# Rotations of q and k spread over units 5 to 14, and ScalarE's exponentials ahead of its weight copy, in a two-layer mixing encoder on one core

## The chip, the cores and the metric

The kernel runs on one core of one Trainium2 chip. The metric is the device time of one execution in microseconds. The core's engines are TensorE (PE, with its weight loads as PEld), VectorE (DVE), ScalarE (ACT), GpSimd (POOL) and the DMA queue of SyncE (SP).

## What is computed

Two layers over x of 256 tokens by 1024 channels, float32. The part of a layer that matters here is its beginning:

```
h  = rms_norm(x, norm_mix[l])
z  = h @ w_in[l]
qa, ka, va, qb, kb, vb, uc, gz = split(z)
qa, ka = axial rotary of rms_norm per head           # 8 and 2 heads of 64
ya = softmax(qa ka^T / 8) va @ w_branch_a            # grouped-query attention
qb, kb = 1-D rotary of rms_norm per head             # 12 heads each
yb = three dilated windows over qb, kb, vb, mixed by their softmax denominators, @ w_branch_b
yc = pooled(uc) @ w_branch_c
gates = sigmoid(gz + b_gate)
x  = x + (gates_a*ya + gates_b*yb + gates_c*yc) @ w_out
x  = x + SwiGLU(rms_norm(x, norm_ffn))
```

## The kernel before

The semaphores and the order of every engine are written out by hand. The weights of a layer come as 68 units of 1 MB (128 partitions by 2048 numbers); "unit t" or "step t" below is one of them. SyncE loads unit t+4 into a ring of four buffers when TensorE is done with unit t. float32 products are made of three products of a rounded type: a weight w is split into `w_hi`, a rounded copy that **ScalarE** makes (line 546), and `w_lo = w_raw - w_hi`, which **VectorE** makes (line 695) when the copy is done. The activations are split in the same way. A unit is 24 TensorE matmuls of 512 columns: for each half of the tokens (m = 0, 1) eight with `w_hi` (lines 976, 978) and four with `w_lo` (line 987). Units 0 to 25 are the columns of w_in, in 13 chunks z0 to z12 of two units each. From z5 on all chunks use the same two PSUM banks, bank 0 for m = 0 and bank 1 for m = 1, so the first matmul of an even unit waits until the chunk before has been read out of bank 0 (`wait_free`).

Each engine runs the same loop over t. At step t, before the change:

- TensorE: the transposes of `turns_before(t)`; the scores of an attention pair at odd t from 11 to 25 (`scores`; lines 1077 and 1086); `values` of the pair before at odd t from 13 on (line 1110); the unit's 24 matmuls, with the transposes of `turns_within(t)` between its halves.
- ScalarE: the copies of `turns_before(t)`; its `split` of unit t+2; at odd t from 11 to 25 the exponentials of the pair (`softmax_exp`, lines 583, 585, 591); the copies of `turns_within(t)`; at odd t up to 13 the reading out of a z chunk (lines 661, 662).
- VectorE: the row maxima of the pair (`row_max`, lines 808, 813); its `split` of unit t+2; the pair's normalisation (`norm_probs`, lines 827, 831); low parts of transposed tiles (line 734); the normalisation of what was rotated at t-1 (`norm_rotated`, line 802); the rotations of step t (`rotate`, lines 770 to 794); at odd t from 15 to 25 the reading out of a gate chunk (line 922), m = 0 and then m = 1.

There are 16 softmax tiles in 8 pairs. The normalised tiles of pair p (step t = 11 + 2p) are transposed by TensorE ahead of unit t+1: `("probs", 2p)`, four transposes, and `("probs", 2p+1)`, four more, each behind a wait for its own tile (`probs_ready`). Pairs 0 to 3 are branch A, pairs 4 to 7 branch B.

A row of `REGIONS` is a group of heads; its last entry names the steps at which `rotate` runs for m = 0 and m = 1. `("qk", i)` in the two turn tables are transposes of rotated heads (4 transposes for two tiles of 128 columns). All transposes take banks 6 and 7 by turns, and ScalarE's copy sets a bank free.

The order that VectorE follows at step t is in these lines:

```python
if p is not None:
    row_max(lay, 2 * p); row_max(lay, 2 * p + 1)
...
for j in splits_at(t):
    split(lay, j)
if p is not None:
    norm_probs(lay, 2 * p); norm_probs(lay, 2 * p + 1)
```

Of the kernel before, what the change touches and what calls it, by code (L numbers as in the profile page):

```python
# [26 lines left out]
HD = 64  # L27
# [29 lines left out]
QK_A_Q, QK_A_K, QK_B_Q, QK_B_K = 0, 512, 640, 1408  # L57
# [15 lines left out]
REGIONS = [  # L73
    ("a_q", QK_A_Q, 8, 0, 0, 0, (2, 3)),
    ("a_k", QK_A_K, 2, 8, 1, 1, (4, 4)),
    ("b_q0", QK_B_Q, 4, 10, 2, 1, (5, 5)),
    ("b_q1", QK_B_Q + 4 * HD, 8, 14, 2, 2, (6, 7)),
    ("b_k0", QK_B_K, 8, 22, 3, 3, (8, 9)),
    ("b_k1", QK_B_K + 8 * HD, 4, 30, 3, 4, (10, 11)),
]  # L80
HEADS = 34
TURNED = len(REGIONS) * MT
# [11 lines left out]


TURNS_BEFORE = {
    6: [("qk", 0)], 7: [("qk", 2)], 14: [("qk", 6)],
    32: [("merged", 2), ("merged", 3)],
    U_DOWN + 7: [("mix_x", 0), ("mix_x", 1)],
}  # L100

TURNS_WITHIN = {
    0: [("mix_x", 2), ("mix_x", 3)], 6: [("qk", 1)],
    10: [("qk", 3)], 11: [("qk", 4)], 12: [("qk", 5)], 14: [("qk", 7)], 15: [("qk", 8)],
    16: [("pool", 0), ("o", 0)], 18: [("pool", 1)], 19: [("o", 1)], 20: [("mixed", 0)], 22: [("mixed", 1)],
    23: [("o", 2)], 27: [("o", 3)], 30: [("merged", 0), ("merged", 1)],
    U_OUT + 3: [("ffn_x", 0), ("ffn_x", 1)], U_FFN: [("ffn_x", 2), ("ffn_x", 3)],
# [8 lines left out]
def pair_at(t, late):  # L116

    p, odd = divmod(t - PAIR_UNIT - late, 2)
    return p if 0 <= p < PAIRS and not odd else None


def turns_before(t):
    out = []
    p = pair_at(t, 1)
    if p is not None:
        out += [("probs", 2 * p), ("probs", 2 * p + 1)]
    out += TURNS_BEFORE.get(t, [])
    i, odd = divmod(t - U_FFN - 5, 2)
    if 0 <= i < FC and not odd:
        out.append(("hidden", i))  # L130
    return out


def turns_within(t):
    return TURNS_WITHIN.get(t, [])
# [67 lines left out]
def splits_at(t, ahead=2):  # L203

    if t < 2:
        return {2: ([1], [2, 3]), 3: ([1, 2], [3])}[ahead][t]
    return [t + 2] if t + 2 < UNITS else []


def build(nc, x, stream, params, b_gate, eye, angles, pooling, mask, out):  # L210
# [3 lines left out]
    with ExitStack() as ctx:  # L214
# [117 lines left out]
        def B(name):  # L332
            return bank[USE[name][0]]
# [14 lines left out]
        def wait_emptied(eng, lay, name):  # L348

            b, k = USE[name]  # L350
            eng.wait_ge(bank_free[b], lay * USES[b] + (k + 2 + EARLY[b]))
# [5 lines left out]
        def free(ins, name):  # L357
            ins.then_inc(bank_free[USE[name][0]], 1)
# [170 lines left out]
        def _(act):  # L529
# [14 lines left out]
            def split(lay, j):  # L544
                act.wait_ge(unit_landed[j % RING], lay * (16 * UNITS // RING) + 16 * (j // RING + 1))
                nc.scalar.activation(w_hi[:, j % RING, :, :].rearrange("p k n -> p (k n)"),  # L546
                                     w_raw[:, j % RING, :, :].rearrange("p k n -> p (k n)"),
                                     ACT.Copy).then_inc(unit_hi, 1)
# [29 lines left out]
            def softmax_exp(lay, i):  # L578

                if i < 8:  # L580
                    act.wait_ge(max_ready, lay * 8 + (i + 1))
                    m, h = i // 4, 4 * (i % 2) + 2 * (i // 2 % 2)
                    nc.scalar.activation(probs[:, i % 2, 0:SEQ], B(("s", i))[:, 0:SEQ], ACT.Exp,
                                         bias=neg_max[:, 2 * i:2 * i + 1], accum_out=den[:, m, h:h + 1])
                    last = nc.scalar.activation(probs[:, i % 2, SEQ:NC], B(("s", i))[:, SEQ:NC], ACT.Exp,
                                                bias=neg_max[:, 2 * i + 1:2 * i + 2],
                                                accum_out=den[:, m, h + 1:h + 2])
                else:
                    m, s = (i - 8) // 4, i % 4
                    wait_emptied(act, lay, ("s", i))  # L590
                    nc.scalar.activation(probs[:, i % 2, :], probs[:, i % 2, :], ACT.Exp, scale=-1.0,
                                         bias=neg_max[:, 2 * i:2 * i + 1],
                                         accum_out=den[:, m, 8 + s:9 + s]).then_inc(exp_done, 1)
                    return
                free(last, ("s", i))
# [12 lines left out]
            for lay in range(DEPTH):  # L608
                for t in range(UNITS):
                    for name in turns_before(t):  # L610
                        turn(lay, name)
                    if t == 0:
                        split_first(lay)
                        if lay == 0:
                            turn(BEFORE, ("mix_x", 1))
                            for name in turns_within(t):
                                turn(lay, name)
                    for j in splits_at(t, ahead=3):
                        split(lay, j)
                    p = pair_at(t, 0)  # L620
                    if p is not None:
                        softmax_exp(lay, 2 * p)
                        softmax_exp(lay, 2 * p + 1)
                    if t in (25, 26):
                        n = t - 25
                        for m in range(MT):

                            wait_emptied(act, lay, (f"z{Z_CHUNKS - 2 + n}", m))
                            nc.scalar.activation(gate_v3[:, m, :, n, :], gate_v3[:, m, :, n, :],
                                                 ACT.Sigmoid).then_inc(gate_done, 1)  # L630
                    if t or lay:
                        for name in turns_within(t):
                            turn(lay, name)
                    if t == 0:
                        for half in range(2):
                            for m in range(MT):

                                b = X_BANKS[half] + m
                                act.wait_ge(bank_free[b], lay * USES[b] + 1)
                                if half == 1:  # L640
                                    act.wait_ge(x1_loaded, 16)
                                x_squares(lay, m, half)
                    if t % 2 == 1 and t // 2 <= POOL_CHUNK:
                        c = t // 2
                        if c == 0:
                            act.wait_ge(x_norm, lay * 2 + 1)
                        if c == 4:
                            act.wait_ge(mask_ready, 1)
                        for m in range(MT):
                            wait_full(act, lay, (f"z{c}", m))  # L650
                            for off, w, to, at in Z_PIECES[c]:
                                dst = (zqk if to == "qk" else zvu)[:, m, at:at + w]
                                src = B((f"z{c}", m))[:, off:off + w]
                                if c == 0:
                                    dst = dst.rearrange("p (j g d) -> p g j d", g=2, d=HD)
                                    src = src.rearrange("p (g j d) -> p g j d", g=2, d=HD)
                                if to == "qk":
                                    square = squares[:, m, at:at + w]
                                    if c == 0:
                                        square = square.rearrange("p (j g d) -> p g j d", g=2, d=HD)  # L660
                                    nc.scalar.activation(square, src, ACT.Square, scale=rstd[:, 0, m:m + 1])
                                last = nc.scalar.activation(dst, src, ACT.Copy,  # L662
                                                            scale=rstd[:, 0, m:m + 1])
                            free(last, (f"z{c}", m))
                    if t in (U_OUT + 3, U_FFN):
                        half = t - U_OUT - 3
                        for m in range(MT):
                            wait_emptied(act, lay, (f"W{half}", m))
                            x_squares(lay, m, half)
                    i, odd = divmod(t - U_FFN, 2)  # L670
                    if 0 <= i < FC and odd:
                        if i == 0:
                            act.wait_ge(x_norm, lay * 2 + 2)
                        for m in range(MT):
                            wait_full(act, lay, (f"f{i}", m))
                            nc.scalar.activation(sg[:, i % 2, m, :], B((f"f{i}", m))[:, 0:256], ACT.Sigmoid,  # L676
                                                 scale=rstd[:, 1, m:m + 1]).then_inc(sig_done, 1)
# [609 lines left out]
```

## Time and profile before

| | |
|---|---|
| median of 3 runs | 838.54 us (838.47 to 838.91) |
| the profiled execution | 838.81 us |
| its span | 837.0 us, 10043 instructions |
| TensorE matmuls busy | 830.0 us (99%), x4012 |
| TensorE weight loads busy | 679.0 us (81%) |
| VectorE busy | 562.2 us (67%) |
| ScalarE busy | 422.8 us (51%) |
| GpSimd busy | 178.0 us (21%) |
| DMA | 157.38 MB, mean 188 GB/s |

Span is from the first to the last instruction of the profiled execution; its own time has 1.8 us around it. Busy times are sums over the span. A matmul's end is modelled, so that neighbours overlap: the distance between two starts is what a matmul costs.

### The profile page before, as it was taken

To read this page: it belongs to the slowest core of one execution; us is meant where nothing else is said; L and a number is where in the kernel's file an instruction comes from. 1 tells how busy PE (TensorE), PEld (TensorE's weight loads), DVE (VectorE), ACT (ScalarE), POOL (GpSimd) and SP (SyncE) were. 2 spreads that over 40 slices of the span, in tenths; PEclk is the share of its full clock that TensorE was granted. 3 is DMA by queue.
4 is the path that set the end of the run, shared out by engine and by line. 5 is a ranking of instruction groups with operands and counts; after the bars stand their busy time and mean duration, and the time that the engine had idled before them with its cause. 6 is when DMAs were issued, how large, how long until landed. Compare 5 with 4: busy or idle time off the path is not lost.

```text
span 837.0 us, 10043 instructions
## 1 busy us (share of the span) xinstructions
PE 830.0 (99%) x4012; PEld 679.0 (81%) x4012; DVE 562.2 (67%) x688; ACT 422.8 (51%) x505; POOL 178.0 (21%) x174
## 2 busy tenths in 40 slices
PE   8999999999999999999999999999999999999998
PEld 7888778888888888888888877878888888888886
DVE  5998565666875766655379985566586766666552
ACT  6766544464454454443456574553833554544430
POOL 1443000000024444430024320000000443444200
PEclk9999999999999999999999999999999999999999
DMA  9745344435457676775455442443455577767651
GB/s 349 280 163 191 121 152 165 150 134 193 157 196 221 199 221 220 227 236 211 168 189 201 175 170 108 176 153 127 155 195 174 197 226 213 214 209 224 208 202 49
DMA packets 46350, 157.38 MB, mean 188 GB/s; under 512 B 26048, under 2 KB 26208, under 8 KB 28896
## 3 DMA queue, kind: packets, MB, share of 16 engines
q1 hardware_dynamic: 44384, 150.48, 53.3%
q0 software_dynamic: 1632, 6.18, 2.1%
q8 instruction: 32, 0.52, 0.2%
q10 hardware_dynamic: 288, 0.08, 0.0%
q14 instruction: 14, 0.11, 0.0%
HBM read 149.91 MB, written 1.05 MB: 180 GB/s over the span
## 4 chain that ended last, share of the span: by engine, by line
PE 97%; DVE 1%; ACT 1%; DMA 1%; issue 0%; SPq 0%
PE bank L976 30%; PE bank L987 29%; PE bank L978 29%; PE bank L1009 4%; PE bank L1110 2%; PE bank L1086 1%; PE bank L1077 1%; PE bank L1050 1%; DMA x_sb<-in_x_dram 1%; PE bank L1056 0%; DVE w_lo L695 0%; DVE w_lo L701 0%; ACT w_hi L546 0%; ACT zvu L662 0%; DVE scratch L719 0%; ACT aT_hi L556 0%
## 5 line engine op out<-in xcount | busy, mean ns | idle before, releaser
L695 DVE TENSOR_TENSOR w_lo<-w_raw,w_hi 128x2048 fp32r<-128x2048 f32 x134 | 309.7, 2313 | 125.3 <-ACT w_hi L546 125.0
L976 PE MATMUL bank<-w_hi,aT_hi 128*128 128x512 f32 x832 | 330.7, 397 | 0.3 <-issue 0.2
L978 PE MATMUL bank<-w_hi,aT_lo 128*128 128x512 f32 x832 | 324.5, 390 | 0.0
L546 ACT ACTIVATE w_hi<-w_raw 128x2048 fp32r<-128x2048 f32 x134 | 256.3, 1914 | 125.0 <-DMA w_raw<-in_stream_dram 124.7
L987 PE MATMUL bank<-w_lo,aT_hi 128*128 128x512 f32 x832 | 223.5, 390 | 0.1
L976 PEld LDWEIGHTS bank<-w_hi,aT_hi 128*128 128x128 f32 x832 | 156.2, 188 | 36.9 <-issue 4.9
L987 PEld LDWEIGHTS bank<-w_lo,aT_hi 128*128 128x128 f32 x832 | 155.6, 188 | 33.2 <-DVE w_lo L695 0.7
L978 PEld LDWEIGHTS bank<-w_hi,aT_lo 128*128 128x128 f32 x832 | 156.4, 188 | 31.2
L484 POOL COPY halves<-hid 128x512 uint16<-128x512 uint16 x44 | 70.6, 1633 | 4.5 <-DVE hid L948 4.5
L976 PE MATMUL bank<-w_hi,hT_hi 128*128 128x512 f32 x176 | 68.7, 390 | 0.0
L978 PE MATMUL bank<-w_hi,hT_lo 128*128 128x512 f32 x176 | 68.5, 389 | 0.0
L493 POOL COPY hT_raw<-turned 128x512 uint16<-128x512 uint16 x44 | 37.7, 903 | 133.7 <-DMA turned<-halves 133.7
L676 ACT ACTIVATE sg<-bank,rstd 128x256 f32<-128x256 f32 x44 | 20.9, 474 | 76.9 <-PE bank L987 70.5
L463 POOL TENSOR_TENSOR sx<-ssx 128x2 f32<-128x2 f32 x4 | 4.0, 1010 | 234.2 <-ACT probsT L599 234.2
L987 PE MATMUL bank<-w_lo,hT_hi 128*128 128x512 f32 x176 | 47.7, 389 | 0.0
L941 DVE SCALAR_TENSOR_TENSOR scratch<-bank,rstd,sg 128x256 f32<-128x256 f32 x44 | 21.2, 481 | 38.3 <-ACT sg L676 38.3
L573 ACT ACTIVATE probsT<-bank 128x512 f32<-128x512 f32 x32 | 17.4, 595 | 43.5 <-PE bank L1009 43.5
L987 PEld LDWEIGHTS bank<-w_lo,hT_hi 128*128 128x128 f32 x176 | 33.0, 188 | 6.9
L976 PEld LDWEIGHTS bank<-w_hi,hT_hi 128*128 128x128 f32 x176 | 33.0, 188 | 6.8
L978 PEld LDWEIGHTS bank<-w_hi,hT_lo 128*128 128x128 f32 x176 | 33.1, 188 | 6.8
L473 POOL DMA_DIRECT2D bias_sb<-in_b_gate_dram x12 | 6.7, 557 | 149.5 <-DVE gates L922 149.5
L459 POOL TENSOR_TENSOR rs<-rs_in,neg_half 128x8 f32<-128x8 f32 (+2 forms) x24 | 33.5, 1397 | 2.0
(97 smaller groups left out, 734.1 us busy)
## 6 DMA issues: line engine op xcount, KB each, us to landing
w_raw<-in_stream_dram SPq DMA_DIRECT2D x135, 1024.0 KB, 4.8
bias_sb<-in_b_gate_dram POOLq DMA_DIRECT2D x12, 256.0 KB, 4.5
par<-in_params_dram POOLq DMA_DIRECT2D x3, 384.0 KB, 3.5
w_raw<-in_stream_dram SPq DMA_DIRECT2D x4, 256.0 KB, 5.6
pool_mat<-in_pooling_dram POOLq DMA_DIRECT2D x1, 1024.0 KB, 5.3
out_dram<-x_sb SPq DMA_DIRECT2D x4, 256.0 KB, 4.0
x_sb<-in_x_dram SPq DMA_DIRECT2D x2, 256.0 KB, 4.4
x_sb<-in_x_dram SPq DMA_DIRECT2D x1, 512.0 KB, 6.6
```

Of the source, the lines that this page charges most:

```text
L459: nc.gpsimd.tensor_tensor(dst[0], dst[1], dst[2], ALU.pow).then_inc(signal, 1)
L484: nc.gpsimd.tensor_copy(halves[:, b, :, h, :], both[:, :, :, h]).then_inc(halves_ready, 1)
L493: nc.gpsimd.tensor_copy(both[:, :, :, :, h], turned[:, b, :, h, :, :].rearrange("p m k t -> p k m t")).then_inc(raw_ready, 1)
L546: nc.scalar.activation(w_hi[:, j % RING, :, :].rearrange("p k n -> p (k n)"), w_raw[:, j % RING, :, :].rearrange("p k n -> p (k n)"), ACT. ...
L573: free(nc.scalar.activation(probsT[:, i % 2, :], B(name)[:, :], ACT.Copy), name)
L676: nc.scalar.activation(sg[:, i % 2, m, :], B((f"f{i}", m))[:, 0:256], ACT.Sigmoid, scale=rstd[:, 1, m:m + 1]).then_inc(sig_done, 1)
L695: nc.vector.tensor_tensor(w[0], w[1], w[2].bitcast(F32), ALU.subtract).then_inc(unit_lo, 1)
L941: made.append(link(nc.vector.scalar_tensor_tensor(scratch[:, 2 * NC + 256 * m:2 * NC + 256 * m + 256], B((f"f{i}", m))[:, 0:256], rstd[:, ...
L976: nc.tensor.matmul(o, src[0][:, k, tok], w_hi[:, slot, wk + i, :], start=first and i == 0, stop=False)
L978: nc.tensor.matmul(o, src[1][:, k, tok], w_hi[:, slot, wk + i, :], start=False, stop=False)
L987: last = nc.tensor.matmul(o, src[0][:, k, tok], w_lo[:, slot, wk + i, :], start=False, stop=final and i == len(tiles) - 1)
L1009: return nc.tensor.transpose(b[:, at:at + P], src, ident[:, :])
```

## The change

Rotations of branch B's q and k run at other steps, three transposes of k (`qk` 6, 7 and 8) are made later, and ScalarE's exponentials of a pair stand ahead of its `split`. VectorE's own order within a step is untouched.

```diff
 REGIONS = [
     ("a_q", QK_A_Q, 8, 0, 0, 0, (2, 3)),
     ("a_k", QK_A_K, 2, 8, 1, 1, (4, 4)),
-    ("b_q0", QK_B_Q, 4, 10, 2, 1, (5, 5)),
-    ("b_q1", QK_B_Q + 4 * HD, 8, 14, 2, 2, (6, 7)),
-    ("b_k0", QK_B_K, 8, 22, 3, 3, (8, 9)),
-    ("b_k1", QK_B_K + 8 * HD, 4, 30, 3, 4, (10, 11)),
+    ("b_q0", QK_B_Q, 4, 10, 2, 1, (5, 6)),
+    ("b_q1", QK_B_Q + 4 * HD, 8, 14, 2, 2, (7, 8)),
+    ("b_k0", QK_B_K, 8, 22, 3, 3, (10, 12)),
+    ("b_k1", QK_B_K + 8 * HD, 4, 30, 3, 4, (14, 14)),
 ]
 TURNS_BEFORE = {
-    6: [("qk", 0)], 7: [("qk", 2)], 14: [("qk", 6)],
+    6: [("qk", 0)], 7: [("qk", 2)],
     32: [("merged", 2), ("merged", 3)],
     U_DOWN + 7: [("mix_x", 0), ("mix_x", 1)],
 }
 TURNS_WITHIN = {
     0: [("mix_x", 2), ("mix_x", 3)], 6: [("qk", 1)],
-    10: [("qk", 3)], 11: [("qk", 4)], 12: [("qk", 5)], 14: [("qk", 7)], 15: [("qk", 8)],
+    10: [("qk", 3)], 11: [("qk", 4)], 12: [("qk", 5)], 15: [("qk", 6)], 17: [("qk", 7), ("qk", 8)],
@@ ScalarE, in the loop over t
-                    for j in splits_at(t, ahead=3):
-                        split(lay, j)
                     p = pair_at(t, 0)
                     if p is not None:
                         softmax_exp(lay, 2 * p)
                         softmax_exp(lay, 2 * p + 1)
+                    for j in splits_at(t, ahead=3):
+                        split(lay, j)
```

**ScalarE, steps 10 to 12 of a layer.** The first row is step 10's copy of a weight unit (`w_hi`); `probs` are the exponentials, `qkT` and `probsT` copies of transposed tiles. Before:

```order
L546 ACTIVATE w_hi<-w_raw 128x2048
L570 ACTIVATE qkT<-bank 128x512
L546 ACTIVATE w_hi<-w_raw 128x2048
L583 ACTIVATE probs,den<-bank,neg_max 128x256
L585 ACTIVATE probs,den<-bank,neg_max 128x256
L583 ACTIVATE probs,den<-bank,neg_max 128x256
L585 ACTIVATE probs,den<-bank,neg_max 128x256
L570 ACTIVATE qkT<-bank 128x512
L662 ACTIVATE zvu<-bank,rstd 128x512 x2
L573 ACTIVATE probsT<-bank 128x512 x2
L546 ACTIVATE w_hi<-w_raw 128x2048
```

The same place with the change:

```order
L546 ACTIVATE w_hi<-w_raw 128x2048
L570 ACTIVATE qkT<-bank 128x512
L583 ACTIVATE probs,den<-bank,neg_max 128x256
L585 ACTIVATE probs,den<-bank,neg_max 128x256
L583 ACTIVATE probs,den<-bank,neg_max 128x256
L585 ACTIVATE probs,den<-bank,neg_max 128x256
L546 ACTIVATE w_hi<-w_raw 128x2048
L570 ACTIVATE qkT<-bank 128x512
L662 ACTIVATE zvu<-bank,rstd 128x512 x2
L573 ACTIVATE probsT<-bank 128x512 x2
L546 ACTIVATE w_hi<-w_raw 128x2048
```

Step 11's copy of unit 13 has moved from ahead of the four exponentials to behind them. The same move is made at each of the eight odd steps from 11 to 25, in both layers.

**VectorE, steps 14 and 15.** The first row is step 14's low part of a weight unit; L808 are the row maxima of pair 2, L827 and L831 its normalisation, L922 the gate chunk z7 read out of banks 0 and 1. Before:

```order
L695 TENSOR_TENSOR w_lo<-w_raw,w_hi 128x2048
L808 TENSOR_REDUCE neg_max<-bank4 128x2
L808 TENSOR_REDUCE neg_max<-bank5 128x2
L695 TENSOR_TENSOR w_lo<-w_raw,w_hi 128x2048
L827 RECIPROCAL rden<-den 128x2
L831 TENSOR_SCALAR probs<-probs,rden 128x256 x2
L827 RECIPROCAL rden<-den 128x2
L831 TENSOR_SCALAR probs<-probs,rden 128x256 x2
L922 SCALAR_TENSOR_TENSOR gates<-bank0,rstd,bias_sb 128x512
L922 SCALAR_TENSOR_TENSOR gates<-bank1,rstd,bias_sb 128x512
```

With the change, the second of two rotations of four heads (the first, the same four rows, stands between the low part and this piece) and what follows it:

```order
L770 TENSOR_REDUCE ss<-gates 128x4
L785 TENSOR_TENSOR scratch<-zqk,rope 128x4x32 x2
L789 TENSOR_TENSOR zqk<-zqk,rope 128x256
L794 TENSOR_TENSOR zqk<-zqk,scratch 128x256
L808 TENSOR_REDUCE neg_max<-bank4 128x2
L808 TENSOR_REDUCE neg_max<-bank5 128x2
L695 TENSOR_TENSOR w_lo<-w_raw,w_hi 128x2048
L827 RECIPROCAL rden<-den 128x2
L831 TENSOR_SCALAR probs<-probs,rden 128x256 x2
L827 RECIPROCAL rden<-den 128x2
L831 TENSOR_SCALAR probs<-probs,rden 128x256 x2
L802 TENSOR_TENSOR zqk<-zqk,rs 128x256 x2
```

The low part of the weights still stands between the row maxima and the normalisation; two rotations of four heads now stand ahead of the maxima, and two normalisations of rotated heads between the pair's normalisation and the two L922 rows, which follow as before.

## Rows read from the trace of the kernel before

**Rows 1.** The page: busy time of each engine; granted TensorE clock in 40 slices.

```profile
PE 830.0 (99%) x4012; PEld 679.0 (81%) x4012; DVE 562.2 (67%) x688; ACT 422.8 (51%) x505; POOL 178.0 (21%) x174
PEclk9999999999999999999999999999999999999999
```

**Rows 2.** Waits: engine, line, who ended them: us in total, times, longest.

```profile
PE bank L1009 <- ACT probsT L573: 0.8, 2, 0.4
```

**Rows 3.** Timeline of TensorE, end of step 13 (start, us, engine, line, what).

```profile
94.30 1.04 PE L1009 MATMUL bank<-ident,probs 128*128 128x128 f32 x8
95.73 0.66 PE L1009 MATMUL bank<-ident,zqk 128*128 128x128 f32 x4 [0.39 <-ACT probsT L573]
96.14 0.48 PE L976 MATMUL bank<-w_hi,aT_hi 128*128 128x512 f32 x1
```

**Rows 4.** Timelines of TensorE, VectorE and ScalarE, steps 9 to 13.

```profile
72.62 1.13 PE L1077 MATMUL bank<-qkT 64*128 64x256 f32 x8
...
79.73 1.03 PE L1009 MATMUL bank<-ident,probs 128*128 128x128 f32 x8
...
86.63 1.14 PE L1077 MATMUL bank<-qkT 64*128 64x256 f32 x8
...
67.53 0.68 DVE L770 TENSOR_REDUCE ss<-gates 128x8 f32<-128x512 f32 x1
...
70.25 2.28 DVE L695 TENSOR_TENSOR w_lo<-w_raw,w_hi 128x2048 fp32r<-128x2048 f32 x1
...
73.05 0.41 DVE L770 TENSOR_REDUCE ss<-gates 128x4 f32<-128x256 f32 x1
...
74.70 1.28 DVE L808 TENSOR_REDUCE neg_max<-bank 128x2 f32<-128x512 f32 x2
...
67.88 1.93 ACT L546 ACTIVATE w_hi<-w_raw 128x2048 fp32r<-128x2048 f32 x1
...
77.23 0.61 ACT L570 ACTIVATE qkT<-bank 128x512 f32<-128x512 f32 x1
```

**Rows 5.** Timelines of TensorE, VectorE and ScalarE, steps 17 and 18.

```profile
118.58 1.13 PE L1077 MATMUL bank<-qkT 64*128 64x256 f32 x8
...
126.24 1.04 PE L1009 MATMUL bank<-ident,probs 128*128 128x128 f32 x8
...
119.75 1.29 DVE L808 TENSOR_REDUCE neg_max<-bank 128x2 f32<-128x512 f32 x2 [1.98 <-PE bank L1077]
120.95 2.28 DVE L695 TENSOR_TENSOR w_lo<-w_raw,w_hi 128x2048 fp32r<-128x2048 f32 x1
...
124.07 0.62 DVE L831 TENSOR_SCALAR probs<-probs,rden 128x256 f32<-128x256 f32 x2
...
127.85 1.92 ACT L546 ACTIVATE w_hi<-w_raw 128x2048 fp32r<-128x2048 f32 x1
...
129.80 2.29 DVE L695 TENSOR_TENSOR w_lo<-w_raw,w_hi 128x2048 fp32r<-128x2048 f32 x1 [2.61 <-ACT w_hi L546]
```

**Rows 6.** Timelines of TensorE, ScalarE and VectorE, step 19.

```profile
134.43 1.15 PE L1086 MATMUL bank<-qkT 64*128 64x256 f32 x12
...
142.10 1.03 PE L1009 MATMUL bank<-ident,probs 128*128 128x128 f32 x8
...
137.77 0.58 ACT L566 ACTIVATE oT_hi<-bank 128x512 fp32r<-128x512 f32 x1
...
139.04 0.16 DVE L827 RECIPROCAL rden<-den 128x1 f32<-128x1 f32 x1
...
140.23 0.69 DVE L734 TENSOR_TENSOR oT_lo<-bank,oT_hi 128x512 fp32r<-128x512 f32 x1
140.83 0.74 DVE L922 SCALAR_TENSOR_TENSOR gates<-bank,rstd,bias_sb 128x512 f32<-128x512 f32 x1
```

**Rows 7.** Timeline of VectorE and TensorE's loads, end of step 11, second layer.

```profile
491.31 0.62 DVE L831 TENSOR_SCALAR probs<-probs,rden 128x256 f32<-128x256 f32 x2
...
492.04 0.42 PEld L1009 LDWEIGHTS bank<-ident,probs 128*128 128x128 f32 x4 [0.21 <-issue]
```

## The prediction, on record before the changed kernel ran

> **What bounds the kernel.** I read the page first, then the waits, then the timelines of single steps. TensorE's matmuls are busy for 830.0 of 837.0 us, at the full granted clock in every slice [rows 1]. The waits show almost nothing in front of it: in the middle of the program one place in each layer, 0.8 us in two waits [rows 2]. The program is TensorE's list of matmuls, one after the other. So little is to be won, and whatever comes late for TensorE is lost in full. The question is which deliveries have slack, and how much.
>
> One rule speaks for slack in TensorE itself. Its weight loads are busy for 81% only [rows 1]. But from the scores to the next transposes of probabilities TensorE takes 7.66 us in step 17 and 7.67 in step 19 [rows 5, 6], though VectorE and ScalarE are busy with different things there: it goes at one pace and has nothing to catch up with. The Trainium skill (Trainium Kernel Development and Optimization, Performance Expectations) calls matmul busy time a bad metric and weight-load busy time a good one; by that, 19% would be left in TensorE and waits could vanish in it. The rows speak against it here.
>
> **What is removed.** At the end of step 13 the transposes of `("qk", 6)` stand right behind eight transposes of probabilities, and need the bank that ScalarE is still reading. They would start 8 x 0.11 us after 94.30, at 95.17, and start at 95.73 [rows 3]: 0.56 us. With the change, qk 6 is made within unit 15, where its bank is long free. Gain 0.56 us per layer. The transposes themselves are the same in number, so that they cost TensorE what they did. Ends for this term: 0.4 (the idle time alone) and 0.6.
>
> **What the moved exponentials do.** VectorE's order in an odd step is: row maxima, low part of unit t+2, normalisation. Its low part waits for ScalarE's copy of unit t+2. Before, that copy was made one step early: in step 17 the low part starts right behind the maxima, at 120.95 [rows 5]. Now ScalarE makes it behind the exponentials, and these need the maxima. So maxima, exponentials, weight copy, low part and normalisation become one chain, and TensorE's transposes wait at its end. For branch A, from the start of the scores:
>
> - maxima start 1.17 us later (118.58 to 119.75) [rows 5];
> - ScalarE is free for its copy 2.53 us after that (74.70 to 77.23, four exponentials between) [rows 4];
> - the copy takes 1.92 us and the low part starts 0.03 later (127.85, 129.80) [rows 5]: 1.95;
> - low part and normalisation of both tiles take 3.74 us (120.95 to 124.07 + 0.62) [rows 5];
> - TensorE's first transpose follows 0.15 us after: in the second layer the normalisation ends at 491.93 and the loads resume at 492.04 [rows 7]; 0.04 more for the matmul is my estimate.
>
> Sum 9.54 us. TensorE wants the second tile four transposes (0.44 us) after the first: 79.73 - 72.62 + 0.44 = 7.55 us after the scores in step 11 [rows 4], 7.66 + 0.44 = 8.10 in step 13, 8.57 in step 15 (a group of four transposes within the unit, 0.47), 9.01 in step 17 (now eight of them within).
>
> Then VectorE's lateness. *Step 11*: step 10 now has a rotation of eight heads. ScalarE's copy of unit 12 ends at 69.80, the low part takes 2.20, the rotation 2.72 (67.53 to 70.25) [rows 4]: the maxima start at 74.75 rather than at 73.79, 0.96 late. (Before, they started at 74.70, since VectorE was behind anyway: the spacing of the rotations wins nothing here.) *Step 13*: with S the second group's start ahead of an even unit (80.17 in step 12), ScalarE's copy starts at S + 1.17 (126.68 to 127.85 [rows 5]), and VectorE is done with low part and rotation of eight at S + 1.17 + 1.95 + 2.20 + 2.72 = S + 8.04. The scores start at S + 6.46 (86.63 [rows 4]), so the maxima could at S + 7.63: 0.41 late. *Step 15*: two rotations of four heads, 1.65 each (73.05 to 74.70 [rows 4]), end at S + 8.62, the maxima could start at S + 7.16, since unit 14 has lost its transposes: 1.46 late. *Step 17*: on time.
>
> Stalls of branch A: step 11, 9.54 + 0.96 - 7.55 = 2.95; step 13, 9.54 + 0.41 - 8.10 = 1.85; step 15, 9.54 + 1.46 - 8.57 = 2.43; step 17, 9.54 - 9.01 = 0.53. Together 7.76 us.
>
> Branch B, steps 19 to 25: ScalarE is free for the copy 3.34 us after the scores' start (134.43 to 137.77), copy and hand-over 1.95, low part 2.20, normalisation 1.28 (139.04 to about 140.32) [rows 6], hand-over 0.15: 8.92. Wanted at 7.67 + 0.44 = 8.11. Stall 0.81, four times: 3.24 us.
>
> **A second wait behind the normalisation.** From z7 on VectorE reads the gate chunk out of bank 0 after the normalisation, and the next even unit's first matmul needs that bank. Before, it was read 2 us early. Now, with E the end of the normalisation, TensorE's transposes start at E + 0.15 and the unit at E + 0.53, while the reading starts at E - 0.09 and takes 0.74 [rows 6], so that the bank is free for TensorE at E + 0.80: 0.27 us lost, after steps 15, 17, 19, 21 and 23. Where something stands between, it adds: in step 15 two normalisations of four heads (an estimate of 0.34 each from the 0.41 of a reduce over the same columns [rows 4]), in step 19 the low part of a transposed tile, 0.60 (140.23 to 140.83 [rows 6]), in step 23 half of that. Together 1.35 + 0.68 + 0.60 + 0.30 = 2.93 us. No row of before shows this wait; its ends are 0 (were the bank free in time) and 5 x 0.9 = 4.5 (were the whole reading ahead of TensorE).
>
> Moved to no cost: the later exponentials don't delay ScalarE's other copies beyond what TensorE has lost already; the low part of unit t+2 is needed two units on; DMA issues follow TensorE.
>
> **The sum.** First layer: 7.76 + 3.24 + 2.93 - 0.56 = 13.4 us. The second has the same steps, less 0.2, which its step 11 lost before already (the 0.21 us that the loads stood idle [rows 7]): 13.2. Together 26.6. From the profiled 838.81 us that makes 865.4; the median of the runs is 0.27 lower, so 865.1 us.
>
> **Rivals.**
>
> 1. *Only the chain counts.* The gate bank is free in time. For it: no row shows such a wait. Against: the order of VectorE. 865.1 - 5.9 = 859.2 us. Chance 12%.
> 2. *VectorE is late in every odd step,* not in three of eight, as its even steps now begin later against TensorE: another 0.5 us in each of 16 steps, 873 us. Against: step 17's maxima waited for TensorE with 1.98 us to spare [rows 5]. Chance 10%.
> 3. *The chain is shorter,* as ScalarE's copy overlaps something that I set in line; half of the stalls, 852 us. Chance 7%.
> 4. *Not slower.* TensorE catches up: if matmuls behind a wait could start closer together, a stall of under 3 us in 16 would be made good within a unit, and what is left is the removed wait, 838.5 - 1.3 = 837.2 us. It decides if a unit's matmuls can take less than they do in steps 17 and 19. The equal 7.66 and 7.67 us there speak against it. Chance 4%. It is the mechanism of the skill's rule above.
> 5. *TensorE's clock falls.* In step 11 TensorE now stands idle for some 2.7 us ahead of the first group (9.54 + 0.96, less about 0.7 for the second tile's normalisation, less 7.11). The granted clock is at its upper level, 2.4 GHz, in all slices, and no idle time of this length stands in them [rows 1, 2]. At 1.2 GHz one unit would take some 5.5 us more (a unit without extras lasts 5.99 us from S to the scores, 0.5 of them transposes); two such places make 876 us. The Trainium skill (TensorE: Matmul & The Clock Gate, The HAM clock gate) says that an idle TensorE is put back to its lower clock. Chance 6%.
>
> **How the numbers follow.** The forecast has 60%. Its own ends: the removed wait 0.4 to 0.6, the bank wait 0 to 4.5 per layer, and 0.3 us either way on each of eight chains per layer. The range, 854 to 874, takes in the forecast, rivals 1 and 2, some 82%. A measurement of this kernel can tell 0.2% (1.7 us) from no change. Faster by more than that has no mechanism, as TensorE idles for so little: 1%. Within: rival 4, less a part, 3%. Slower: 96%.
>
> **What would show it.** Right: in odd steps 11 to 25 ScalarE's L546 stands behind L583/L585/L591, VectorE's L695 is released by ACT w_hi, and TensorE's second group of `probs` transposes by DVE L831, 16 times, the longest in step 11; TensorE's even units 16 to 24 open behind DVE gates L922. The wait for ACT probsT at step 14 is gone. TensorE's matmul busy time stays near 830 us and the span grows by its idle time. Wrong: the `probs` transposes 7.7 us behind the scores as before; or a PEclk under 9 in a slice; or stalls at places not named, as behind `w_lo` or a bank that ScalarE frees.

## The result, and the profile after

The changed kernel takes 867.56 us (median of 6 runs, 865.54 to 869.27) against 838.81 (6 runs, 838.47 to 840.32): ratio 1.0338, 95% interval 1.0319 to 1.0357. The forecast was 865.1. The profiled execution took 868.52 us, its span is 866.7 us.

The page and the waits of the kernel after (for a wait: us in total, times, longest):

```profile
PE 843.1 (97%) x4012; PEld 681.8 (79%) x4012; DVE 562.7 (65%) x688; ACT 423.0 (49%) x505; POOL 177.5 (20%) x174
...
DVE w_lo L695 <- ACT w_hi L546: 173.9, 106, 4.7
...
PE bank L1009 <- DVE probs L831: 14.5, 14, 2.5
...
PEld bank L976 <- DVE gates L922: 4.7, 10, 0.8
```

VectorE and ScalarE do the same work as in [rows 1]. TensorE has two releasers that it did not have before: the normalisation of the probabilities (L831), and the reading of the gate chunk (L922). The wait for ACT probsT [rows 2] is gone. Matmul busy time has grown by 13 us, though the matmuls are the same, and the forecast had it near 830. Some 5 us of it are slow stretches of TensorE, see below. The rest I put down to how it is counted: a matmul's record outlasts the next one's start, and in front of each wait that tail now counts as busy. TensorE waits for over 0.05 us 36 times here and 8 times before; with pairs 0 and 2 in the old order (below), where the clock holds, it waits 26 times and is busy for 835.5 us. No run shows this reading by itself.

Timelines of the kernel after, step 11 (to be set beside [rows 4]):

```profile
71.83 1.13 PE L1077 MATMUL bank<-qkT 64*128 64x256 f32 x8
...
81.62 1.35 PE L1009 MATMUL bank<-ident,probs 128*128 128x128 f32 x8 [2.52 <-DVE probs L831]
...
73.97 1.28 DVE L808 TENSOR_REDUCE neg_max<-bank 128x2 f32<-128x512 f32 x2
78.46 2.29 DVE L695 TENSOR_TENSOR w_lo<-w_raw,w_hi 128x2048 fp32r<-128x2048 f32 x1 [3.21 <-ACT w_hi L546]
...
81.58 0.62 DVE L831 TENSOR_SCALAR probs<-probs,rden 128x256 f32<-128x256 f32 x2
...
76.50 1.93 ACT L546 ACTIVATE w_hi<-w_raw 128x2048 fp32r<-128x2048 f32 x1
```

It reads as a chain. Maxima at 73.97, VectorE then idle for 3.21 us until ScalarE has made its exponentials and the weight copy (76.50 to 78.43), low part from 78.46, normalisation until 82.20. TensorE's first group of transposes comes 9.79 us after the scores, not 7.11, and the second, by the single records, 10.52 us after, not 7.55.

Step 19 to the opening of unit 20 (to be set beside [rows 6]):

```profile
144.33 1.15 PE L1086 MATMUL bank<-qkT 64*128 64x256 f32 x12
...
152.64 1.22 PE L1009 MATMUL bank<-ident,probs 128*128 128x128 f32 x8 [0.48 <-DVE probs L831]
154.40 0.50 PE L976 MATMUL bank<-w_hi,aT_hi 128*128 128x512 f32 x1 [0.54 <-DVE gates L922]
...
149.61 2.29 DVE L695 TENSOR_TENSOR w_lo<-w_raw,w_hi 128x2048 fp32r<-128x2048 f32 x1 [2.79 <-ACT w_hi L546]
...
153.61 1.40 DVE L922 SCALAR_TENSOR_TENSOR gates<-bank,rstd,bias_sb 128x512 f32<-128x512 f32 x2
```

Two waits stand one behind the other: the transposes for the normalisation, and then unit 20 for bank 0, which VectorE reads from 153.61 on.

The granted clock, in stretches of 3.2 or 3.3 us behind long waits and in one further on (columns: stretch, then its length, busy us and instructions of PE, PEld, DVE, ACT and POOL, granted clock, DMA):

```profile
83.40:86.60 3.20, 3.20 (x9) 2.55 (x8) 1.16 (x1) 2.00 (x2) 0.00 (x0) 0.50 0.00 0
86.60:88.00 1.40, 1.40 (x9) 1.17 (x9) 1.40 (x2) 0.22 (x1) 0.00 (x0) 0.99 0.00 0
...
117.40:120.60 3.20, 2.71 (x8) 1.94 (x7) 1.83 (x4) 2.50 (x3) 0.62 (x1) 0.50 0.36 151
509.90:513.20 3.30, 3.30 (x11) 2.62 (x10) 0.50 (x2) 2.57 (x3) 0.00 (x0) 0.50 0.17 72
544.00:547.20 3.20, 2.95 (x9) 2.21 (x9) 2.03 (x5) 2.50 (x3) 0.62 (x1) 0.50 0.49 205
```

and TensorE's timeline in the first of them:

```profile
82.73 0.47 PE L976 MATMUL bank<-w_hi,aT_hi 128*128 128x512 f32 x1
83.04 0.48 PE L978 MATMUL bank<-w_hi,aT_lo 128*128 128x512 f32 x1
83.31 0.63 PE L976 MATMUL bank<-w_hi,aT_hi 128*128 128x512 f32 x1
83.74 0.63 PE L978 MATMUL bank<-w_hi,aT_lo 128*128 128x512 f32 x1
84.17 0.63 PE L976 MATMUL bank<-w_hi,aT_hi 128*128 128x512 f32 x1
```

Four times, behind steps 11 and 15 of each layer, the clock stands at 0.50, the lower of its levels (1.2 GHz), and matmuls start 0.43 us apart rather than 0.23. The page's 40 digits, which the forecast took as the sign, don't show it: each averages over 22 us, and a 9 stands for 90% or more. TensorE's rows where the second stretch begins:

```profile
116.24 1.47 PE L1009 MATMUL bank<-ident,probs 128*128 128x128 f32 x8 [1.92 <-DVE probs L831]
...
118.20 0.80 PE L976 MATMUL bank<-w_hi,aT_hi 128*128 128x512 f32 x1 [0.49 <-DVE gates L922]
```

Against the forecast's terms, in us, first layer; measured are TensorE's start times after against before, by the single records (for step 17 against the rotations alone, since eight transposes have moved into unit 17):

| term | forecast | measured |
|---|---|---|
| step 11, second group late | 2.95 | 2.97 |
| step 13 | 1.85 | 1.46 |
| step 15 | 2.43 | 2.37 |
| step 17 | 0.53 | 0.54 |
| steps 19 to 25 | 3.24 | 3.05 |
| gate bank, five units | 2.93 | 2.65 |
| wait of qk 6 removed | -0.56 | -0.56 |
| slow clock, two stretches | 0 | 2.8 |
| sum | 13.4 | 15.3 |

From the scores of step 11 to unit 35 TensorE took 15.45 us more in the first layer and 15.05 in the second. At the first scores the profiled execution after was 0.8 us ahead of the one before (71.83 against 72.62), as it was at the first matmul of unit 0 (8.34 against 9.12) already, from shorter waits for the first loads; no part of the change is in that stretch. The same start lies between 71.50 and 72.82 us in the profiles of all kernels here.

### The profile page after: what moved, and what is told of

Its sections match the earlier page's. It is cut to its first block, busy times and chain, and to the rows that moved or that the text cites. A ratio compares the mean times of both kernels' runs of the same rounds, so it can differ in the third digit from the quotient of the medians.

```text
span 866.7 us, 10043 instructions
## 1 busy us (share of the span) xinstructions
PE 843.1 (97%) x4012; PEld 681.8 (79%) x4012; DVE 562.7 (65%) x688; ACT 423.0 (49%) x505; POOL 177.5 (20%) x174
## 4 chain that ended last, share of the span: by engine, by line
PE 81%; DVE 9%; ACT 7%; issue 2%; DMA 1%; SPq 0%; DVEq 0%
PE bank L976 25%; PE bank L978 25%; PE bank L987 25%; DVE w_lo L695 4%; ACT w_hi L546 4%; PE bank L1009 3%; ACT probs L591 1%; PE bank L1086 1%; DVE probs L831 1%; PE bank L1050 1%; ACT probs L583 1%; DVE probs L813 1%; ACT probs L585 1%; DMA x_sb<-in_x_dram 1%; PE bank L1077 0%
## 5 line engine op out<-in xcount | busy, mean ns | idle before, releaser
L976 PE MATMUL bank<-w_hi,aT_hi 128*128 128x512 f32 x832 | 334.1, 402 | 2.6 <-DVE gates L922 2.3
L976 PEld LDWEIGHTS bank<-w_hi,aT_hi 128*128 128x128 f32 x832 | 158.0, 190 | 42.1 <-issue 5.6
L484 POOL COPY halves<-hid 128x512 uint16<-128x512 uint16 x44 | 73.5, 1698 | 4.5 <-DVE hid L948 4.5
L493 POOL COPY hT_raw<-turned 128x512 uint16<-128x512 uint16 x44 | 35.8, 859 | 132.8 <-DMA turned<-halves 132.8
L1009 PE MATMUL bank<-ident,probs 128*128 128x128 f32 x128 | 20.6, 287 | 15.4 <-DVE probs L831 14.5
L457 POOL TENSOR_SCALAR rs_in<-ss 128x8 f32<-128x8 f32 (+2 forms) x24 | 7.7, 319 | 128.0 <-DVE ss L770 127.7
```

What stands on the lines that cost most here:

```text
L484: nc.gpsimd.tensor_copy(halves[:, b, :, h, :], both[:, :, :, h]).then_inc(halves_ready, 1)
L493: nc.gpsimd.tensor_copy(both[:, :, :, :, h], turned[:, b, :, h, :, :].rearrange("p m k t -> p k m t")).then_inc(raw_ready, 1)
L976: nc.tensor.matmul(o, src[0][:, k, tok], w_hi[:, slot, wk + i, :], start=first and i == 0, stop=False)
L1009: return nc.tensor.transpose(b[:, at:at + P], src, ident[:, :])
```

## The experiments

### The exponentials alone

```diff
 the kernel before, ScalarE's loop
-                    for j in splits_at(t, ahead=3):
-                        split(lay, j)
                     p = pair_at(t, 0)
                     if p is not None:
                         softmax_exp(lay, 2 * p)
                         softmax_exp(lay, 2 * p + 1)
+                    for j in splits_at(t, ahead=3):
+                        split(lay, j)
```

> The kernel before with ScalarE's exponentials ahead of its weight copy, and nothing else of the change. Theory (one chain of maxima, exponentials, copy, low part, normalisation): from the scores to TensorE's second group of transposed probabilities 10.45 us in step 11, 9.54 in steps 13 and 17, 9.55 in step 15, 8.9 in steps 19 to 25; waits of 2.9 + 1.44 + 0.97 + 1.44 + 3.05 us per layer, and of 2.0 us for the gate bank. The 0.56 us wait of qk 6 stays. Together 23.6 us more than before, 862.4 us, and 1.6 us more for each time the granted clock falls behind step 11 (so up to 865.6). Rival (the placing of the rotations and the late transposes of k carry the cost): within 1 us of before, 838.8. Rival (clock falls carry it): waits as above, but the matmul starts half as dense over far more than 3 us, over 870.

Measured 863.97 us (862.36 to 864.44), ratio 1.0299 (1.0284 to 1.0313). TensorE's waits in steps 11 to 17 of the first layer (timeline; step 19's and later ones, 0.5 us each, are left out):

```profile
82.53 1.40 PE L1009 MATMUL bank<-ident,probs 128*128 128x128 f32 x8 [2.49 <-DVE probs L831]
...
100.19 1.35 PE L1009 MATMUL bank<-ident,probs 128*128 128x128 f32 x8 [1.01 <-DVE probs L831]
...
116.89 1.35 PE L1009 MATMUL bank<-ident,probs 128*128 128x128 f32 x8 [0.53 <-DVE probs L831]
...
134.43 1.36 PE L1009 MATMUL bank<-ident,probs 128*128 128x128 f32 x8 [1.01 <-DVE probs L831]
```

and in step 11 of the second layer:

```profile
508.10 1.36 PE L1009 MATMUL bank<-ident,probs 128*128 128x128 f32 x8 [3.01 <-DVE probs L831]
```

From scores to second group: 10.49, 9.55, 9.55, 9.56 us, and 8.90 in branch B, as the chain has it. So this one move carries the loss (25.6 us against the kernel before, of the change's 28.8), and the rival that put it on the rotations is out. One thing was not expected: in step 11 of the second layer it was 11.01 us. There VectorE, with the rotations at their old steps, starts its maxima 2.63 us after the scores, in the first layer 2.11.

### The rotations and k's transposes alone

The change without the hunk above.

> The change without the move of the exponentials: rotations of B's q and k and the turns of k as in the change, ScalarE's order as before. Theory: nothing of the chain is left; the maxima of step 15 are 1.46 us late against 2.7 us of slack, so no wait; the waits of 0.56 us at step 14 in both layers go, and the 0.16 us in step 11 of the second layer stays or goes: 837.6 us (1.1 to 1.3 less than before, ratio 0.9986). Rival (the rotations cost): 840 us or more, with DVE L831 as releaser of transposes in step 15.

Measured 836.81 us (11 runs, 836.53 to 839.0), ratio 0.9983 (0.9974 to 0.9992). Where [rows 3] had a transposes' wait, there is none:

```profile
93.32 1.04 PE L1009 MATMUL bank<-ident,probs 128*128 128x128 f32 x8
94.11 0.47 PE L976 MATMUL bank<-w_hi,aT_hi 128*128 128x512 f32 x1
```

Step 15's second group comes 8.57 us after the scores, as TensorE's own work has it. Unit 16 opens 0.50 us behind it rather than 0.36: the two normalisations of rotated heads ahead of bank 0's reading cost 0.14 us even here.

### K's transposes alone

```diff
 the kernel before, turn tables alone
-    6: [("qk", 0)], 7: [("qk", 2)], 14: [("qk", 6)],
+    6: [("qk", 0)], 7: [("qk", 2)],
-    ... 14: [("qk", 7)], 15: [("qk", 8)],
+    ... 15: [("qk", 6)], 17: [("qk", 7), ("qk", 8)],
```

> The kernel before with the three transposes of k moved as in the change, and nothing else. Theory (the whole gain is the bank wait of 0.56 us at step 14): the waits go, from step 15's end the next unit opens 0.36 us behind the second group again (0.50 with the rotations of the change), and 1.1 us are won: 837.2 us, ratio 0.9986, no slower than with the rotations spaced. Rival (the spacing of the rotations is what wins): ratio 1.000.

Measured 837.0 us (11 runs), ratio 0.9983 (0.9974 to 0.9992). The same ratio as with the rotations moved too. So the gain is the transposes': the traces put 1.1 of the 1.5 us in the two layers' attention steps, and the rest is no more than the start of the program varies by. The gain of the spacing, if there is one, is under the noise. The traces show both sides of it: with the old spacing the second layer's step 11 has its second group 7.79 us after the scores (7.55 with the new), and unit 16 opens after 0.36 us (0.50).

### VectorE's normalisation ahead of its low part

```diff
 the change, VectorE's loop
+                    if p is not None:
+                        norm_probs(lay, 2 * p)
+                        norm_probs(lay, 2 * p + 1)
                     for j in splits_at(t):
                         split(lay, j)
-                    if p is not None:
-                        norm_probs(lay, 2 * p)
-                        norm_probs(lay, 2 * p + 1)
```

> The change with VectorE's normalisation of a pair ahead of its low part. Theory: TensorE's transposes of probabilities wait for nothing (7.55 to 8.98 us from the scores to the second group, by TensorE's own work), but the gate bank is now read behind the late low part: waits of some 2.0 us behind step 15 and 0.5 + 0.2 behind steps 19 and 23 in each layer, 842.9 us, granted clock 1.0 throughout. Rival (the gate bank does not limit): 837.5 us. Rival (the exponentials' place costs by itself, whatever VectorE's order): over 850 us.

Measured 842.20 us (841.61 to 843.59), ratio 1.0043 (1.0026 to 1.0060). The transposes wait for nothing (second group 7.55, 8.10, 8.57 and 9.02 us after the scores in steps 11 to 17), so that the exponentials' place costs only through VectorE's order. What is left is the bank:

```profile
109.09 1.03 PE L1009 MATMUL bank<-ident,probs 128*128 128x128 f32 x8
111.88 0.50 PE L976 MATMUL bank<-w_hi,aT_hi 128*128 128x512 f32 x1 [1.75 <-DVE gates L922]
```

Behind step 15 unit 16 opens 1.99 us late, behind steps 19 and 23 0.42 and 0.10 us: 2.5 us per layer, 2.7 expected.

### Bank 0 read ahead of the low part

```diff
 the change, VectorE's loop; read_gates has the lines of the gate chunk for the m that it is given
+                    read_gates(lay, t, (0,))
                     for j in splits_at(t):
                         split(lay, j)
                     if p is not None:
                         norm_probs(lay, 2 * p)
                         norm_probs(lay, 2 * p + 1)
...
-                        for m in range(MT):
+                    read_gates(lay, t, (1,))
```

> The change, with VectorE's reading of bank 0's gate chunk (m = 0) moved from behind the normalisation to ahead of the low part, where VectorE stands idle. Theory (the gate bank holds up the even units 16 to 24 by 2.65 us per layer): these waits go; the low part starts 0.3 us later in step 17 and 0.46 later in steps 19, 21 and 23, which lengthens the chain by 1.7 us: net 0.95 us less per layer, 865.6 against 867.6 of the change. Rival (the bank is free in time, what stands behind the normalisation is something else): no wait goes and the chain is longer, 871.

Measured 866.73 us (864.93 to 867.53), ratio 1.0329 (1.0313 to 1.0345) against the change's 1.0338. Step 19 (here L843 reads the chunk, L1013 are the transposes):

```profile
148.75 0.75 DVE L843 SCALAR_TENSOR_TENSOR gates<-bank,rstd,bias_sb 128x512 f32<-128x512 f32 x1 [2.73 <-PE bank L991]
149.42 2.28 DVE L695 TENSOR_TENSOR w_lo<-w_raw,w_hi 128x2048 fp32r<-128x2048 f32 x1
...
152.44 1.22 PE L1013 MATMUL bank<-ident,probs 128*128 128x128 f32 x8 [1.08 <-DVE probs L831]
```

Units 16 to 24 open 0.38 us behind the second group, unless the clock is low: the bank wait is real and gone. But the low part starts later than I took it, and in step 25 as well: the second group comes 9.49, 9.55, 9.55 and 9.55 us after the scores in steps 19 to 25 (8.90 in the change), 0.2 later in step 17. That is 2.7 us given back for 2.65 won, not 1.7; the median moved less than the two intervals are wide. The mechanism held, the size of the second half did not.

### Pairs 0 and 2 in the old order

```diff
 the change, ScalarE's loop
                     p = pair_at(t, 0)
+                    if p in (0, 2):
+                        for j in splits_at(t, ahead=3):
+                            split(lay, j)
...
+                    if p not in (0, 2):
                         for j in splits_at(t, ahead=3):
                             split(lay, j)
```

> The change with ScalarE's old order in steps 11 and 15 alone (pairs 0 and 2), where the longest waits were. Theory: no wait in those two steps but 0.2 us for the gate bank; step 13 waits 1.85 us (0.4 more than in the change, where a slow stretch of TensorE had covered VectorE's lateness), steps 17 to 25 as in the change: 13.6 us more than before, 852.4 us, granted clock 1.000, since idle times of 1 us have not lowered it. Rival (the clock falls after any wait for a chain): clock under 1.000 and 3 us or more on top, 855 or more.

Measured 851.39 us (851.28 to 852.67), ratio 1.0155 (1.0142 to 1.0169). The mean granted clock was 0.999 in the profiled run and 1.000 in the three others; in the profile it falls only behind TensorE's last matmul, so that the rival of a slow clock behind any wait for the chain is out. The longest wait of TensorE in the attention steps is step 13's:

```profile
94.89 1.35 PE L1013 MATMUL bank<-ident,probs 128*128 128x128 f32 x8 [1.56 <-DVE probs L835]
```

Its second group comes 10.10 us after the scores; in the change it was 9.56. The forecast had 9.95. So VectorE is late there by 0.55 us when TensorE is not slow. In the change the slow stretch behind step 11 covers this: from step 11's second group to the scores of step 13 it is 8.08 us there and 6.47 here, and the maxima start 1.17 us after the scores there and 1.73 here.

### Pair 0 alone

The kernel before, with the exponentials ahead of the weight copy in step 11 only.

> The kernel before with the exponentials ahead of the weight copy in step 11 alone (pair 0). Theory: one wait per layer, 2.9 us and 2.75 us longer than before, 844.5 us at full clock, plus 1.6 us for each time the granted clock falls behind it: between 844.5 and 847.7. Rival (a wait spreads, as the following steps start late): over 849. Rival (later slack takes part of it up): under 843.

Measured 846.66 us (845.66 to 848.90), ratio 1.0101 (1.0084 to 1.0117). TensorE's timeline, second layer:

```profile
497.10 1.94 PE L1013 MATMUL bank<-ident,probs 128*128 128x128 f32 x8 [3.00 <-DVE probs L835]
...
514.51 0.66 PE L1013 MATMUL bank<-ident,zqk 128*128 128x128 f32 x4 [0.39 <-ACT probsT L573]
```

The second row is the wait of qk 6, which stays. The first layer has:

```profile
81.84 1.35 PE L1013 MATMUL bank<-ident,probs 128*128 128x128 f32 x8 [3.08 <-DVE probs L835]
```

TensorE's distance to the kernel before is 2.46 us at unit 14 of the first layer and 2.47 from there to the layer's end: a wait neither spreads nor is made up. It is 3.5 us in length rather than the 2.9 expected, as VectorE starts its maxima 2.70 us after the scores. That lateness isn't fixed: over all profiles with the old rotations it is 2.1 us in first layers whose scores start at 72.3 us or later, and 2.4 to 2.7 in first layers that start at 71.6 or earlier and in the second layers; with the new ones it is 2.14 each time. The four runs give the clock's price: 845.66 and 845.85 us at a mean of 0.998, 847.47 at 0.996, 848.90 at 0.994: 1.6 us for each 0.002, as far as four runs tell. The last lies above the 847.7 that was expected at most.

### The order that follows from all this

```diff
 the change, VectorE's loop
+                    if p is not None:
+                        norm_probs(lay, 2 * p)
+                        norm_probs(lay, 2 * p + 1)
+                    read_gates(lay, t, (0,))
                     for j in splits_at(t):
                         split(lay, j)
```

(and without the two `norm_probs` below; bank 1 is read where both banks were).

> The change with VectorE's order in odd steps: maxima, normalisation, bank 0's gate chunk, low part, the rest. Theory: neither the transposes nor the even units wait, the low part has two units of time: 837.5 us, the 1.1 to 1.3 us of the removed waits under before. Rival (low part now late for its own unit, or rotations late): waits of TensorE at L987 for DVE L695, 840 or more.

Measured 836.24 us (9 runs, 836.18 to 837.32), ratio 0.9976 (0.9967 to 0.9986): 2.1 us under the kernel before by the medians. The traces put 1.5 us of that in the two layers' attention steps. There TensorE waits for no other engine, as in step 11; unit 16 opens 0.36 us behind the second group.

```profile
78.62 1.03 PE L1013 MATMUL bank<-ident,probs 128*128 128x128 f32 x8
79.41 0.48 PE L980 MATMUL bank<-w_hi,aT_hi 128*128 128x512 f32 x1
```

> The kernel of the experiment e7 (exponentials first, VectorE's normalisation and bank 0 ahead of its low part, k's transposes late) with the rotations at their old steps. Theory: no wait in front of the probabilities' transposes either way, so the same as e7 within 0.1%, 836.3 us. Rival (with the exponentials early, VectorE's backlog of rotations in step 11 matters): 837 or more, with TensorE waiting for DVE L831 in step 11 of the second layer.

With the rotations back at their old steps: 837.16 us (11 runs), ratio 0.9986 (0.9977 to 0.9995). The intervals of the two overlap. The trace has 0.3 us of it, in step 11 of the second layer (second group at 7.67 rather than 7.55, the unit 0.58 behind it rather than 0.36); another 0.8 is the start of the first scores (72.33 against 71.51), where the profiles differ anyway. So a loss by the old rotations isn't shown beyond the 0.3. Nor is it shown that this order beats k's transposes alone (0.9983).

## Why the prediction was right, and where it was not

- **What bounds the kernel** held: TensorE at one pace, nothing made up. The wait of pair 0 alone stayed the same for the rest of the layer. Rival 4 is out. The Trainium skill (Trainium Kernel Development and Optimization, Performance Expectations) takes weight-load busy time, not matmul busy time, as a good measure of how close a kernel is to its roofline. By its 81% TensorE would have had room for the waits; the runs show none made up, so here the 99% of the matmuls is the measure that counts.
- **The removed wait** held: 0.56 us per layer, shown by itself with k's transposes alone (1.1 us for both layers in the traces, 1.5 by the medians).
- **The chain** held link by link, within 0.1 us in steps 11, 15 and 17. It is VectorE's order that makes it: with the normalisation ahead of the low part the same exponentials cost nothing.
- **VectorE's lateness** was sized right for steps 11 and 15. In step 13 it did not show (1.46 instead of 1.85), for a reason that the forecast did not have: TensorE was slow just before.
- **The gate bank**, which no row of before showed, held: 2.65 against 2.93 us per layer. Rival 1 is out, by the change's own rows and by two experiments. Rivals 2 and 3 are out too: VectorE was late in two of a layer's eight steps (three where the clock held), and no link overlapped another.
- **The step that failed** is that TensorE's clock stays at its upper level. It was rival 5, at 6%. The fall is there in every profile with waits of 2.5 us or more (the change, the exponentials alone, bank 0 ahead, pair 0 alone), on top of the rest and not in its place. Its size was wrong the other way: I took one whole unit at 1.2 GHz, 5.5 us; the low stretches cost 1.6, 1.2 and less. In the profiled execution the two layers took 30.5 us more, 5.3 of them by the clock; the other 25.2 were forecast as 26.6, and the start was 0.8 us quicker. So it took 3.1 us more than forecast, and the medians say 2.5. That the number came so close is in part luck: terms sized 1.4 us too large and the quicker start made up for some of the 5.3. The Trainium skill (TensorE: Matmul & The Clock Gate, The HAM clock gate) says that an idle TensorE is put back to its lower clock. The trace of the change agrees, at 0.50 in four stretches, but not every long wait had such a stretch behind it, see the last section.
- **"The spacing of the rotations wins nothing"** is true of the old order, where the normalisation has slack. With the exponentials first it saves up to 0.5 us in step 11 and loses 1.4 in step 15 (10.94 against 9.55 us from scores to second group with the exponentials alone).

## What to carry to other kernels

Moving a producer's work later is safe only if no engine that waits for it has something more urgent queued behind that wait: look at the order of the *consumer*, not at the slack of the moved instruction. Here the low part had two units of time, but the normalisation stood behind it. And behind the first late delivery look for the next one: what is queued behind it on the same engine (the gate bank) becomes late with it.

When one engine sets the time, each wait can be added up from single rows, and the sum was good here to 0.4 us per step. Long waits in front of TensorE then need a term of their own for its clock.

## What the runs showed of the hardware

Behind idle times of TensorE of 2.5 us and (in step 15) 1.9 us, with a shorter wait soon after, the granted clock fell to 0.50 in the stretches shown, and came back while TensorE went on with its matmuls. It did not fall behind each: in the profile with the exponentials alone it stood at 0.50 behind the 2.49 us of the first layer and at 1.00 behind 3.01 us in the second, and with pair 0 alone at 1.00 behind 3.08 us in the first and at 0.50 in the second, at the end of 3.00 us. Behind 1.56 us (pairs 0 and 2 in the old order) it stayed at 1.00:

```profile
83.70:86.90 3.20, 3.20 (x10) 2.55 (x9) 1.82 (x6) 2.49 (x3) 1.55 (x2) 0.50 0.13 54
509.00:513.00 4.00, 4.00 (x23) 3.35 (x22) 2.67 (x7) 3.07 (x4) 1.55 (x2) 1.00 0.07 27
```

(both with the exponentials alone; columns as above).

So the same program has several times. The changed kernel's six runs stand in two groups: 865.54, 865.56 and 866.85 us at a mean clock of 0.996, 868.26, 868.52 and 869.27 at 0.992. The kernel before, which has none of these waits, has such runs too: three of 49 with a mean of 0.997, at 839.8 to 840.0 us where the medians are 838.3 and 838.4. What decides in a run whether the clock falls, these runs don't tell.
